# Gating the expert rows as they leave PSUM and adding them to x in DRAM by accumulating scatters

**Profiler page.** How to read it: one execution, slowest core, us unless ns; L and a number is a source line. 1 busy time by engine, 2 the same in 40 slices (tenths; PEclk the granted TensorE clock), 3 DMA queues, 4 the chain that set the end, 5 groups by cost and what they waited for, 6 DMA issues and landing times.

```text
span 2002.7 us, 21529 instructions
## 1 busy us (share of the span) xinstructions
PE 1624.1 (81%) x8889; PEld 841.8 (42%) x8889; DVE 388.7 (19%) x837; ACT 203.7 (10%) x509; POOL 169.2 (8%) x342
## 2 busy tenths in 40 slices
PE   4899999999997499988678888777778778778750
PEld 2455554444455244436344444434444344444420
DVE  2110000052733300034110110110110111111106
ACT  2100000001442100011000000000000000000003
POOL 5010000000020100001201101101001011011002
PEclk9899999999997699965789889999999999999985
DMA  9976775242981423170699999999999999999953
GB/s 323 376 274 241 305 293 185 88 140 96 394 280 57 147 84 105 63 293 22 229 425 425 427 427 427 427 428 427 421 427 425 422 427 423 424 425 424 424 243 136
DMA packets 100002, 602.26 MB, mean 301 GB/s; under 512 B 15349, under 2 KB 17509, under 8 KB 64745
## 3 DMA queue, kind: packets, MB, share of 16 engines
q1 hardware_dynamic: 83810, 559.14, 68.9%
q0 software_dynamic: 15328, 36.16, 5.2%
q10 hardware_dynamic: 816, 6.29, 0.8%
HBM read 594.65 MB, written 28.10 MB: 311 GB/s over the span
## 4 chain that ended last, share of the span: by engine, by line
PE 48%; DMA 42%; DVE 5%; issue 2%; ACT 1%; POOL 1%; SPq 0%; POOLq 0%; DVEq 0%; ACTq 0%
DMA ring<-in_w_expert_up 32%; PE bank L1044 8%; PE bank L794 8%; PE bank L778 6%; PE bank L1127 6%; DMA zbuf<-h_rows,cur 5%; PE bank L1148 3%; DMA ring<-in_w_ada 3%; PE bank L738 3%; PE bank L725 2%; PE bank L704 1%; PE bank L729 1%; DMA xbuf<-in_x_sample 1%; PE bank L1110 1%; DMA h_rows<-zbuf 1%
## 5 line engine op out<-in xcount | busy, mean ns | idle before, releaser
L1127 PE MATMUL bank<-ring,zbuf 128*64 128x256 f32 x4096 | 463.7, 383 | 83.4 <-DMA ring<-in_w_expert_up 77.0
L1127 PEld LDWEIGHTS bank<-ring,zbuf 128*64 128x64 f32 x4096 | 291.4, 138 | 263.5 <-DMA ring<-in_w_expert_up 98.0
L1148 PE MATMUL bank<-ring,hbuf 128*64 128x512 f32 x1024 | 263.5, 673 | 17.7 <-ACT hbuf L1383 17.7
L1044 PE MATMUL bank<-ring,hbuf 128*128 128x512 f32 x384 | 167.4, 599 | 4.4 <-DVEq L1721 4.4
L794 PE MATMUL bank<-ring,hbuf 128*128 128x512 f32 x384 | 165.9, 593 | 3.5 <-ACT xbuf L1235 3.5
L1148 PEld LDWEIGHTS bank<-ring,hbuf 128*64 128x64 f32 x1024 | 80.8, 156 | 180.5 <-issue 179.0
L778 PE MATMUL bank<-hbuf,ring 128*128 128x384 f32 x384 | 127.1, 489 | 0.0
L1044 PEld LDWEIGHTS bank<-ring,hbuf 128*128 128x128 f32 x384 | 73.8, 193 | 98.8 <-issue 98.8
L794 PEld LDWEIGHTS bank<-ring,hbuf 128*128 128x128 f32 x384 | 72.6, 190 | 96.7 <-issue 90.8
L1841 DVE TENSOR_SCALAR hbuf<-hbuf 128x256 f32<-128x256 f32 x32 | 9.4, 294 | 529.5 <-ACT hbuf L1375 529.5
L778 PEld LDWEIGHTS bank<-hbuf,ring 128*128 128x128 f32 x384 | 72.0, 190 | 57.6 <-issue 9.0
(11 more groups left out here) (371 smaller groups left out, 1154.4 us busy)
## 6 DMA issues: line engine op xcount, KB each, us to landing
ring<-in_w_expert_gate SPq DMA_DIRECT2D x64, 2048.0 KB, 25.3
ring<-in_w_expert_up SPq DMA_DIRECT2D x64, 2048.0 KB, 26.7
ring<-in_w_expert_down SPq DMA_DIRECT2D x64, 2048.0 KB, 22.9
ring<-in_w_ada SPq DMA_DIRECT2D x96, 1024.0 KB, 8.6
ring<-in_w_in SPq DMA_DIRECT2D x32, 1024.0 KB, 7.1
ring<-in_w_out SPq DMA_DIRECT2D x16, 1024.0 KB, 5.0
ring<-y_rows ACTq DMA_DIRECT2D x3, 2048.0 KB, 12.3
h_rows<-zbuf POOLq DMA_DIRECT2D x3, 1024.0 KB, 11.6
```

What stands on the lines that cost most here:

```text
L1044: last = mm(bank[3 * (b % 2) + t][:, :], hT[:, k, t * P:(t + 1) * P], w[:, kk_, :], start=(k == 0), stop=(k == KC - 1))
L1127: last = mm(bank[2 + u][64 * q:64 * q + 64, 256 * (j // 4):256 * (j // 4) + 256], xeT[u][:, k % 8, k // 8, :], w[:, kk_, 256 * q:256 * q + ...
L1148: last = mm(bank[5 + n][64 * q:64 * q + 64, :], hidT[u][:, k % 2, k // 2, :], unit(8 + k)[:, 1024 * q + QN * n:1024 * q + QN * n + QN], st ...
```

**Timings so far.**

| | us |
|---|---|
| time, median of 3 runs | 2006.73 (2001.03 to 2009.18) |
| time of the profiled execution | 2004.38 |
| its span | 2002.7 |
| TensorE matmul busy | 1624.1 (81%) |
| VectorE busy | 388.7 (19%) |
| ScalarE busy | 203.7 (10%) |
| GpSimd busy | 169.2 (8%) |

**Task.**

```python
def moe_ffn(h, w_rg, b_rg, w_re, b_re, w_eg, w_eu, w_ed):
    ...
    top_v, top_i = lax.top_k(lg_in, TOP_K)             # 2 of 32 experts for each row
    gates = jax.nn.softmax(top_v, axis=-1) * p_sel
    e_idx = (g_sel * EXPERTS_PER_GROUP + top_i).astype(jnp.int32)
    y = expert_dispatch(x2, e_idx, gates, w_eg, w_eu, w_ed)
    return y.reshape(B, T, D)

# expert: (silu(rows @ w_eg[e]) * (rows @ w_eu[e])) @ w_ed[e], hidden 512
    x = x + gt2 * moe_ffn(h, w_rg, b_rg, w_re, b_re, w_eg, w_eu, w_ed)   # gt2: one vector for each sequence
...
y_prompt = rmsnorm(xp, g_final)
y_sample = rmsnorm(xs, g_final)
```

**Patch.** The slot table now holds the row's number and its gate (two words instead of one). For each expert the kernel finds for every slot which of the nine sequences its row belongs to, puts the gate into that place of a 128x128 one-hot matrix, transposes it on TensorE and multiplies it by the nine gt2 vectors; the product, the two gates of each element multiplied, is copied to SBUF by ScalarE. VectorE multiplies the expert's product by it on its way out of PSUM. x is written to DRAM ahead of the experts, and each expert's rows are added to it by an accumulating scatter; each scatter waits until the one before has landed. The last stage reads the sum, normalises and stores. The broadcast of gt2 over all columns ahead of the experts is gone.

```diff
-        stab = sb("stab", [P, NE])
         dest_i = sb("dest_i", [P, 2 * NT], I32)
-        tok_i = sb("tok_i", [P, 2 * NT], I32)
-        gate = sb("gate", [P, 2, NT])
+        pay = sb("pay", [P, 2 * NT, 2], I32)
+        pay_gate = pay[:, :, :].bitcast(F32)[:, :, 1].rearrange("p (k t) -> p k t", k=2)
+        ocur_i = sb("ocur_i", [P, 2], I32)
...
-        y_dram = nc.dram_tensor("y_rows", (4 * TOK, D // 2), F32, kind="Internal").ap()
-        slots_dram = nc.dram_tensor("slot_table", (NE * TOK + P, 1), I32, kind="Internal").ap()
+        sum_dram = nc.dram_tensor("sum_rows", (2 * TOK, D // 2), F32, kind="Internal").ap()
+        slots_dram = nc.dram_tensor("slot_table", (NE * TOK + P, 2), I32, kind="Internal").ap()
...
+            sp.wait_ge(moe_done, 1)
+            for t in range(NT):
+                sp.dma_start(x[:, t, :], sum_rows[t]).then_inc(sum_in[t], 16)
+            for t in range(NT):
+                sp.wait_ge(fin_rdy, t + 1)
+                sp.dma_start(yout[t], x[:, t, :]).then_inc(fin_out, 16)
+            sp.wait_ge(fin_out, 16 * NT)
...
-                                     tok_i[:, c:c + 1], None).then_inc(slots_set, 16)
+                                     pay[:, c, :], None).then_inc(slots_set, 16)
...
-                g.indirect_dma_start(y_dram, bass.IndirectOffsetOnAxis(idx.bitcast(U32), 0), ysb[u], None,
-                                     bounds_check=pairs_max, oob_is_err=False).then_inc(sct[u], 16)
+                g.indirect_dma_start(sum_dram, bass.IndirectOffsetOnAxis(idx.bitcast(U32), 0), ysb[u], None,
+                                     bounds_check=rows_max, oob_is_err=False, compute_op=ALU.add).then_inc(sct[u], 16)
...
+            pool.wait_ge(tabs, 2)
+            pool.wait_ge(sum_out, 16 * NT)
 
             def expert_rows(i):
                 for u in range(2):
@@ -622,9 +636,10 @@
                     wait_count(pool, eT_ps, 2 * i + u)
                     column(gcur[:, 1 - u, :], gtab, 2 * i + (u + 1))
                     gather(gcur[:, 1 - u, :], 1 - u)
+                    g.tensor_copy(kg_cur[:, u, :].unsqueeze(2), kg_tab[:, :, bass.ds(2 * i + u, 1)]).then_inc(kg_rdy, 1)
+                    column(scur[:, u, :], gtab, 2 * i + u)
                     pool.wait_ge(y_v, 2 * i + (u + 1))
-                    pool.wait_ge(y_a, 2 * i + (u + 1))
-                    column(scur[:, u, :], stab, 2 * i + u)
+                    wait_count(pool, sct[1 - u], 16 * i + 16 * u)
                     scatter(scur[:, u, :], u)
...
-            for t in range(NT):
-                pool.wait_ge(fin_rdy, t + 1)
-                if t < 2:
-                    g.tensor_tensor(x[:, t, :], x[:, t, :], gfin, ALU.mult).then_inc(fin_mul, 1)
-                    pool.wait_ge(fin_mul, t + 1)
-                g.dma_start(yout[t], x[:, t, :]).then_inc(fin_out, 16)
-            pool.wait_ge(fin_out, 16 * NT)
...
-            pe.wait_ge(h2_v, 12)
-            spread(5, GATE_BANKS[1], 8)
-
             pe.wait_ge(dest_rdy, 1)
             pe.wait_ge(ov_rdy, 1)
-            pe.wait_ge(gbc_sb, 16)
...
             def hidden_T(u, e):
+                pe.wait_ge(oh_sb, e + 1)
+                wait_count(pe, hT_sb, e)
+                for n in range(2):
+                    tr(bank[4][:, 256 + n * P:256 + (n + 1) * P], oh[u][:, n, :], ident[:, :])
                 pe.wait_ge(hid_sb, e + 1)
...
+                wait_count(pe, gs_sb, e)
+                for n, b in enumerate((7, 2 + u)):
+                    last = mm(bank[b][:, :], ohT[u][:, n, :], modr[:, 5, :], start=True, stop=True)
+                last.then_inc(gs_ps, 1)
...
+            for t in range(NT):
+                nc.scalar.dma_start(sum_rows[t], x[:, t, :]).then_inc(sum_out, 16)
...
-            def y_copy(u, e, sct_need):
+            def turn_copy(u, e):
                 act.wait_ge(hT_ps, e + 1)
-                cp(hidT[u].rearrange("p c q s -> p (c q s)"), bank[4][:, 0:256]).then_inc(hT_sb, 1)
-                act.wait_ge(unit_used, U_MOE + UE + e * UE)
-                wait_count(act, sct[u], sct_need)
-                cp(ysb[u][:, QN:2 * QN], bank[6][:, :]).then_inc(y_a, 1)
+                cp(turned[u], bank[4][:, :]).then_inc(hT_sb, 1)
+                act.wait_ge(gs_ps, e + 1)
+                cp(gs[u][:, 0:QN], bank[7][:, :])
+                cp(gs[u][:, QN:2 * QN], bank[2 + u][:, :]).then_inc(gs_sb, 1)
...
-            act.wait_ge(moe_done, 1)
             for t in range(NT):
-                nc.scalar.dma_start(yk[t], y_rows[t]).then_inc(yk_in[t], 16)
-
-            def gated(t):
-
-                act.wait_ge(yk_in[t], 16)
-                af(yk[t][:, 0, :], yk[t][:, 0, :], ACT.Copy, scale=gate[:, 0, t:t + 1]).then_inc(y_gated, 1)
-
-            gated(0)
-            gated(1)
-            for t in range(NT):
-                act.wait_ge(fin_sum, t + 1)
+                act.wait_ge(sum_in[t], 16)
                 if t:
                     act.wait_ge(fin_sq, t)
                 af(sqf, x[:, t, :], ACT.Square, accum_out=stat[:, t:t + 1]).then_inc(fin_sq, 1)
                 inv_rms(fin_sq, t + 1, slice(t, t + 1), slice(t, t + 1), D)
-                if t == 0:
-                    gated(2)
-                if t < 2:
-                    act.wait_ge(fin_rs, t + 1)
-                    af(x[:, t, :], x[:, t, :], ACT.Copy, scale=rs[:, 0, t:t + 1]).then_inc(fin_rdy, 1)
...
+            def kind_of(out, tok):
+
+                link(ts(out, tok, float(2 * P), None, ALU.is_ge))
+                for b in range(1, DEC_B):
+                    link(stt(out, tok, float(2 * P + DEC_T * b), out, ALU.is_ge, ALU.add))
+
+            kind_of(kg_tab[:, 0, 0:NE], tab_f)
+            cp(kg_tab[:, 1, 0:NE], tab_a[:, :, 1].bitcast(F32))
+            link(v.memset(kinds, -1.0))
+            for q in range(2):
+                for n in range(2):
+                    last = cp(kinds[64 * q:64 * q + 64, n, 64 * q + 32 * n:64 * q + 32 * n + 32], iota_e[64 * q:64 * q + 64, :])
+            link(last)
+            cp(stat[:, 44:45], stat[:, 0:1]).then_inc(tabs, 1)
...
+            def owners(u):
+
+                for n in range(2):
+                    last = ts(oh[u][:, n, :], kinds[:, n, :], kg_cur[:, u, 0:1], kg_cur[:, u, 1:2], ALU.is_equal, ALU.mult)
+                last.then_inc(oh_sb, 1)
+
+            def y_gated(u, e, sct_need):
+                dve.wait_ge(gs_sb, e + 1)
                 dve.wait_ge(unit_used, U_MOE + UE + e * UE)
                 wait_count(dve, sct[u], sct_need)
-                cp(ysb[u][:, 0:QN], bank[5][:, :]).then_inc(y_v, 1)
+                for n in range(2):
+                    c = slice(QN * n, QN * n + QN)
+                    last = tt(ysb[u][:, c], bank[5 + n][:, :], gs[u][:, c], ALU.mult)
+                last.then_inc(y_v, 1)
...
-            fin = Chain(dve, ev_v)
-            fin.n = 8
             dve.wait_ge(gfin_in, 16)
-
-            def normed(t):
+            for t in range(NT):
                 refine(t + 6, slice(t, t + 1), slice(t, t + 1), D)
-                if t < 2:
-
-                    dve.nop().then_inc(fin_rs, 1)
-                    return
                 stt(x[:, t, :], x[:, t, :], rs[:, 0, t:t + 1], gfin, ALU.mult, ALU.mult).then_inc(fin_rdy, 1)
-
-            for t in range(NT):
-                y0, y1 = yk[t][:, 0, :], yk[t][:, 1, :]
-                dve.wait_ge(y_gated, t + 1)
-                fin(stt(y0, y1, gate[:, 1, t:t + 1], y0, ALU.mult, ALU.add))
-                fin(tt(y0, y0, gbc[:, t // 2, :], ALU.mult))
-                tt(x[:, t, :], x[:, t, :], y0, ALU.add).then_inc(fin_sum, 1)
-                if t:
-                    normed(t - 1)
-            normed(NT - 1)
```

More of the change, by code:

```diff
@@ L144, in encoder_step @@
         cur = sb("cur", [P, 8, 1], I32)
-        gcur, scur, ocur_i = cur[:, 0:2, :], cur[:, 2:4, :], cur[:, 4, :]
+        gcur, scur = cur[:, 0:2, :], cur[:, 2:4, :]
         ocur = stat[:, 56:60].unsqueeze(2)
@@ L173, in encoder_step @@
         cT = dbuf[:, 2048:2560].rearrange("p (k r) -> p k r", k=KC)
-        empty = arena[:, 7200:7297].bitcast(I32)
+        empty = arena[:, 5888:6082].bitcast(I32)
         tri_le = arena[:, 6144:6272]
@@ L216, in encoder_step @@
         br = kflat[:, 576:612]
-        tab_a = hbuf[:, 5120:5152].bitcast(I32)
-        tab_f = hbuf[:, 5152:5248].rearrange("p (q e) -> p q e", q=3)
+        tab_a = hbuf[:, 5120:5184].bitcast(I32).rearrange("p (e a) -> p e a", a=2)
+        tab_f = hbuf[:, 5184:5216]
+        kg_tab = hbuf[:, 5280:5346].rearrange("p (a e) -> p a e", a=2)
+        kg_cur = hbuf[:, 5346:5350].rearrange("p (u a) -> p u a", u=2)
+        kinds = hbuf[:, 5376:5632].rearrange("p (n r) -> p n r", n=2)
+        oh = [hbuf[:, 5632 + 256 * u:5888 + 256 * u].rearrange("p (n r) -> p n r", n=2) for u in range(2)]
         gbc = dbuf[:, :].rearrange("p (q c) -> p q c", q=2)
@@ L231, in encoder_step @@
         hid = [hbuf[:, 512 + 256 * u:768 + 256 * u] for u in range(2)]
```

(107 more changed lines are left out.)

**After the run.** The edit cost 4.0% of the run time.

The changed kernel takes 2087.74 us (median of 4 runs, 2083.23 to 2092.74) where the kernel before took 2007.95 us beside it. The ratio is 1.0401, with a 95% interval of 1.036 to 1.0441: 4% slower. The span of the profiled execution grew from 2002.7 to 2087.9 us.

A forecast was written before the change was run, and what follows sets the result against it. The prediction took the expert stage to be bound by the DMA engines at 425 GB/s. Its terms, -30 (tail) + 3 (bare compute) + 12 (accumulation) - 1 (index arithmetic), sum to -16 us, so 1991 us, range 1974 to 2007 us.

The forecast's parts named there:

- The stage is bound by the DMA engines, and work added on the compute engines hides in TensorE's waits for weights: Expert stage, about 969 to 1940 us: DMA engines at 425 GB/s set the pace; added compute hides, except about 3 us.
- Two gate matmuls of about 0.6 us each: Expert stage, per expert: two added 128x512 matmuls of about 0.6 us on TensorE, hidden in waits except behind the last weights.
- The accumulating scatters cost 12 us of DMA work, part of it overlapped: Expert stage: scatters of 6.3 MB also read their destination, 15 or 18 us more; with possible overlap taken as 12 us.
- the 15 to 18 us of a second pass over the bytes: Expert stage: reading the scatters' 6.3 MB destinations takes 15 us at 425 GB/s, 18 us at the software queue's 347 GB/s.
- The copy of x is free, the shorter index arithmetic gives 1 us: Copying x to DRAM falls where DMA engines move 22 GB/s and costs nothing; shorter index arithmetic gives back 1 us.
- The tail gives 30 us back: First reload to last multiply's end: 46.5 us become 16 us, as 3.1 MB is read back instead of 6.3; saves 30 us.
- The small steps behind the last square: Tail, between the last square of 1.89 us and one multiply of 2.35 us: small steps of about 1.5 us.
- the way from the last multiply to the end: End of the kernel, behind the last multiply: 11.7 us, taken to stay unchanged.
- The strongest way to the other side: Accumulating scatter costs DMA engines four times its bytes, not twice: stage grows 45 us, kernel about 2024 us; slower overall 0.08.
- 3 for work left bare: Expert stage, behind the last weights: compute work added by the change can't hide there and costs about 3 us.

**Why the prediction was wrong.**

The main cause of the 4% loss is a loop that the change lengthened until it, and no longer the DMA engines, set the pace: the down matmuls' result must be scattered before GpSimd issues the gather that the next turn's hidden rows stand behind in TensorE's order. In the changed kernel one turn of it is 34.3 us, where the weights need 30.4. With the gather issued one expert ahead and nothing left out, the kernel took 1994.3 us instead of 2087.7; with the gate matmuls merely moved into the wait for that gather, it took 1987.8 us.

**The stage is bound by the DMA engines, and work added on the compute engines hides in TensorE's waits for weights.** This is the step that failed. The reading of the kernel before was right as far as it went: 425 GB/s, and a wait of 1.69 us for a pair of up weights. But such a wait tells only that the weights came last there. The loop over the gather was nearly as long. From the kernel before: the timeline, TensorE's waits over 1010 to 1940 us (in total, times, longest), and the gather's median from issue to landing:

```profile
...
1899.43 8.53 PE L1148 MATMUL bank<-ring,hbuf 128*64 128x512 f32 x32 [0.54 <-ACT hbuf L1383]
...
1911.62 1.03 POOL L603 DMA_INDIRECT zbuf<-h_rows,cur  x1 [0.16 <-issue]
...
1925.72 1.16 PE L1110 MATMUL bank<-ident,zbuf 128*128 128x128 f32 x8
...
1930.34 8.44 PE L1148 MATMUL bank<-ring,hbuf 128*64 128x512 f32 x32 [0.54 <-ACT hbuf L1383]
...
```

```profile
...
PE bank L1127 <- DMA ring<-in_w_expert_up: 77.0, 46, 2.4
...
PE bank L1110 <- DMA zbuf<-h_rows,cur: 38.9, 16, 5.2
...
```

```profile
...
zbuf<-h_rows,cur POOLq DMA_INDIRECT x31, 14.1
...
```

From the end of one expert's down matmuls (L1148) to the issue of the next gather were 3.66 us (1907.96 to 1911.62), the gather took 14.1 us, and transposes of the gathered rows (L1110), transposes of the hidden rows, their copy and down matmuls took 1.16, 0.50, 0.54 and 8.44 us: 28.4 us of a turn of 30.4, so 2.0 us of room. In fact TensorE waited not only for up weights (46 times, 77.0 us) but also for gathered rows, before 16 of its 31 transposes, 38.9 us in all. 33.0 us of these came in eight turns in a row, from 1017.61 to 1222.58 us, where a turn took 29.3 us, and up to 1164 us the chain of waits ran over the gather: there the loop already set the pace, before anything was added to it. The change put 5.9 us into that loop: 3.78 us of gate matmuls, 0.43 of one-hot transposes, 0.9 between product and gather (two multiplies one after the other, a scatter issue of 1.6 instead of 1.0 us), 1.2 of a later landing of the gather, and 0.8 for transposes of gathered rows at the lower clock; the down matmuls gave 1.3 back, and the copy and small gaps added 0.1. 28.4 and 5.9 are 34.3.

**Two gate matmuls of about 0.6 us each.** Mis-sized. These are the two products of the one-hot matrix with the gt2 vectors. The 599 ns that I took is the duration of one instruction, and a 128x512 float32 matmul is two of them (four instructions for two matmuls). In the changed kernel the pair took 3.78 us in most turns and 1.98 us in some, 3.36 us on average (107.5 us for 32 experts); the ratio of 1.9 is near that of the clock's two levels, 2.4 and 1.2 GHz. The granted clock of the stage fell as the waits grew. From the windows by stage, before and then after (stretch, length, busy time and instructions of PE, PEld, DVE, ACT, POOL, granted clock, DMA share, GB/s):

```profile
...
1710.00:1810.00 100.00, 79.59 (x532) 42.06 (x534) 16.03 (x23) 6.96 (x15) 8.37 (x18) 0.93 1.01 425
...
```

```profile
...
1710.00:1810.00 100.00, 80.17 (x522) 42.86 (x521) 15.72 (x26) 6.72 (x13) 10.65 (x21) 0.86 0.91 372
...
```

The Trainium skill, page "TensorE: Matmul & The Clock Gate", section "HAM oscillation — how this bites in real kernels", describes a loop in which TensorE waits for data in every turn and starts every turn at the lower clock. The trace agrees: 0.86 against 0.93 here, and the transposes behind the wait for the gather took 1.98 us instead of 1.16. The clock is a part of the loss and not all of it. The turns of the changed kernel whose gate matmuls took 1.98 us were still 32.6 to 33.6 us long from gather to gather (1281.05 to 1313.64 us, for one), where the weights need 30.4; with the transposes at 1.16 us too, an estimate from these numbers is 31.8 us or more. And with the gather issued one expert ahead the gate matmuls still took 3.15 us an expert on average, most of it hidden.

**The accumulating scatters cost 12 us of DMA work, part of it overlapped.** Right in kind, low in size: with the gather issued one expert ahead the kernel took 1994.3 us with accumulating and 1973.4 us with plain scatters, 21 us less, against the 15 to 18 us of a second pass over the bytes. In the loop itself the accumulation weighed more, 59 us, since issue, landing and clock all lie on it there; but with plain scatters alone the kernel still took 2028.7 us. The Trainium skill, page "Collectives: The Full Stack", section "The bandwidth ceiling: the fold count and why AG ≠ RS ≠ AR", explains the lower rate of ReduceScatter not by the add in the DMA engines but by the two sources that it reads. If the same holds for a scatter, the scattered 6.3 MB have as many bytes read again, an estimate of 15 us at the 425 GB/s of this trace; the trace agrees roughly, with 17 us more of the software queue's packet time.

**The copy of x is free, the shorter index arithmetic gives 1 us.** Nothing contradicts the first: the copy of x is issued at 940.5 us, ahead of the experts, and the DMA engines moved 315 GB/s from 940 to 950 us where they moved nothing in the kernel before. The stage began at 968.2 us in the profiled execution, against 966.7 before, and between 964.2 and 972.7 us in the four experiments, so a microsecond there can't be read.

**The tail gives 30 us back.** Right: with one sum to read back in place of two picks, from the first reload to the last multiply 29.3 us were saved (46.5 to 17.2), as summed. The small steps behind the last square took 3.2 us and not 1.5. Two terms that I left out or held fixed moved as well: the way from the last multiply to the end, taken as 11.7 us, was 4.2 us with the stores issued from SyncE, and the way from the last product's leaving PSUM to the reload grew from 5.0 to 7.8 us.

**The strongest way to the other side** was named as an accumulating scatter that costs the DMA engines four times its bytes, 2024 us. The loss of 80 us came by a way that was not named.

Put together: -34 us in the tail where -30 were forecast, and +118 us in the expert stage where +15 were, 12 for the accumulation and 3 for work left bare.

**What to carry to other kernels.**

A stage that shows its DMA engines full may have a second limit a few per cent behind the first. Before putting work on an engine with waits, add up each loop that closes over the engines' program orders, above all gather and scatter in one queue's program, and compare it with the period: what is left is the room, not the idle time. And where a gather waits behind a scatter that it has no need of, issue it one turn ahead: here that alone took the kernel from 2087.7 to 1994.3 us. Moving added work out of the loop, into the wait that the loop leaves, did as much (1987.8 us). The two together, and the early gather in the kernel before, were not run.

**What the runs showed of the hardware.**

An accumulating indirect scatter with 128 indices, 48 of which name a half row of 4 KB on average, took 1.61 us of GpSimd to issue, a plain one 1.02 us; the last one of the kernel, with the DMA engines otherwise idle, took 5.7 us from issue to landing, a plain one 2.9 us. Under the load of the weights the medians were 12.0 us after the change and 10.2 us before it. The bytes that the accumulation reads from its destination are in no counter: the HBM bytes read fell from 594.65 to 591.52 MB, by the 3.1 MB that the last stage reads less, and nothing was added for 6.3 MB of destinations. With the gather issued one expert ahead, they are 592.05 MB with accumulating and with plain scatters alike. The Trainium skill, page "DMA: Bandwidth & Descriptors", section "SWDGE vs HWDGE vs iDMA", ties accumulation to DMAs issued from GpSimd. So the accumulating scatters are issued from the same engine as the gathers, and both kinds are in q0, the software queue of the profile's page; a gather behind an accumulating scatter landed 0.9 us later than behind a plain one (15.3 against 14.4 us).

Which instructions meet the lower clock is not told by the length of the wait before them. In the changed kernel with plain scatters TensorE waited 4.35 us for the gather (at 1720.25 us), ran the transposes behind it at the lower level (1.97 us) and the gate matmuls at the higher one (1.98 us). With the gather issued one expert ahead (at 1668.15 us) the transposes followed the up matmuls at once (1.16 us), and the gate matmuls, behind waits of 2.2 and 0.7 us, ran at the lower level (3.62 us).
